# Reordering the end of a hybrid decoder's first mixer: an own buffer for the sample rows, earlier gate sums, one bias product per head, state decay on ScalarE, later state loads

**Trace summary.** One profiled execution on the slowest core, in us unless ns is written; L12 is line 12 of the kernel. 1 busy time (PEld: TensorE's weight loads), 2 busy tenths in 40 slices (PEclk: granted clock), 3 DMA queues, 4 the chain that ended last, 5 costly groups with the idle time before them and its releaser, 6 DMA issues.

```text
span 2178.4 us, 30071 instructions
## 1 busy us (share of the span) xinstructions
PE 2007.7 (92%) x10789; PEld 1648.4 (76%) x10789; DVE 1498.2 (69%) x2172; ACT 1218.9 (56%) x1609; POOL 143.4 (7%) x171
## 2 busy tenths in 40 slices
PE   7989998898799988978986999999999999999996
PEld 6774646774799988968565888888888888888875
DVE  2404644464466456556634999999999999999997
ACT  3331122432444445434223888888888888888875
POOL 2000311002000000121100000000000000000110
PEclk9999997997899999979886999999999999999998
DMA  6334664646454634477525999999999999999993
GB/s 162 118 98 129 208 208 141 223 146 219 139 191 149 211 112 131 155 252 274 209 98 195 381 369 379 376 378 382 367 379 373 389 364 383 369 385 375 372 386 116
DMA packets 236095, 560.25 MB, mean 257 GB/s; under 512 B 10662, under 2 KB 13954, under 8 KB 236006
## 3 DMA queue, kind: packets, MB, share of 16 engines
q1 hardware_dynamic: 213422, 474.87, 61.4%
q0 software_dynamic: 22592, 84.26, 11.4%
HBM read 529.57 MB, written 29.62 MB: 257 GB/s over the span
## 4 chain that ended last, share of the span: by engine, by line
PE 81%; DVE 8%; DMA 5%; ACT 2%; issue 2%; POOL 0%; DVEq 0%; ACTq 0%; POOLq 0%
PE banks L1378 9%; PE banks L1380 9%; PE banks L1379 9%; PE banks L828 6%; PE banks L829 6%; PE banks L830 6%; PE banks L796 6%; PE banks L862 5%; PE banks L1371 5%; PE banks L1369 5%; PE banks L1370 5%; PE banks L882 2%; DVE weight_parts L1784 1%; DMA arena<-in_state_hgrn 1%; PE banks L1388 1%
## 5 line engine op out<-in xcount | busy, mean ns | idle before, releaser
L2400 DVE TENSOR_TENSOR weight_parts<-arena,weight_parts 128x1024 fp32r<-128x1024 f32 x672 | 805.4, 1231 | 63.3 <-ACT weight_parts L1733 32.6
L1733 ACT ACTIVATE weight_parts<-arena 128x1024 fp32r<-128x1024 f32 x672 | 700.9, 1061 | 145.7 <-PE banks L1380 92.0
L1378 PE MATMUL banks<-weight_parts,token_parts 128*128 128x512 f32 x896 | 356.3, 398 | 7.9 <-DVE weight_parts L2400 7.9
L828 PE MATMUL banks<-token_parts,weight_parts 128*128 128x264 f32 x992 | 299.8, 302 | 57.9 <-DVE token_parts L1828 22.7
L1380 PE MATMUL banks<-weight_parts,token_parts 128*128 128x512 f32 x896 | 350.1, 391 | 0.0
L1379 PE MATMUL banks<-weight_parts,token_parts 128*128 128x512 f32 x896 | 349.6, 390 | 0.0
L1427 ACT ACTIVATE weight_parts<-arena 128x1024 fp32r<-128x1024 f32 (+1 forms) x158 | 162.0, 1035 | 252.9 <-PE banks L830 154.7
L829 PE MATMUL banks<-token_parts,weight_parts 128*128 128x264 f32 x992 | 293.4, 296 | 0.0
L830 PE MATMUL banks<-token_parts,weight_parts 128*128 128x264 f32 x992 | 293.2, 296 | 0.0
L1784 DVE TENSOR_TENSOR weight_parts<-arena,weight_parts 128x1024 fp32r<-128x1024 f32 (+1 forms) x158 | 185.6, 1196 | 146.5 <-ACT weight_parts L1427 146.3
L828 PEld LDWEIGHTS banks<-token_parts,weight_parts 128*128 128x128 f32 x992 | 199.2, 201 | 64.9 <-issue 39.3
(11 more groups left out here) (451 smaller groups left out, 2391.9 us busy)
## 6 DMA issues: line engine op xcount, KB each, us to landing
arena<-in_moe_w_gate SPq DMA_DIRECT2D x112, 1024.0 KB, 7.7
arena<-in_moe_w_up SPq DMA_DIRECT2D x112, 1024.0 KB, 7.9
arena<-in_moe_w_down SPq DMA_DIRECT2D x112, 1024.0 KB, 7.4
arena<-in_ev_w_in SPq DMA_DIRECT2D x18, 1024.0 KB, 5.1
arena<-in_cache_mem_k POOLq DMA_DIRECT2D x16, 1024.0 KB, 5.5
arena<-in_cache_mem_v POOLq DMA_DIRECT2D x16, 1024.0 KB, 5.4
arena<-in_od_w_in SPq DMA_DIRECT2D x16, 1024.0 KB, 5.6
arena<-in_ffn_w_gate SPq DMA_DIRECT2D x10, 1024.0 KB, 5.1
```

The costliest lines, as they stand in the source:

```text
L828: mm(b[:, 0:T], hi[:, part], hi_x(c), start=(c == 0), stop=False)
L1378: mm(out, xh, hi[:, cols], start=(c == 0), stop=False)
L1733: f(wr_[:, q % QRING, 0, :], quarter(q), ACT.Copy).then_inc(S("hi_made"), 1)
L2400: TT(wr_[:, q % QRING, 1, :], quarter(q), wr_[:, q % QRING, 0, :].bitcast(F32), ALU.subtract) \
```

**Old kernel.**

| what | value |
| --- | --- |
| time, median of 3 runs (range) | 2172.72 us (2170.42 to 2179.24) |
| profiled execution: its span, the one time that it has | 2178.4 us |
| PE busy | 2007.7 us (92%) |
| DVE busy | 1498.2 us (69%) |
| ACT busy | 1218.9 us (56%) |
| POOL busy | 143.4 us (7%) |
| chain that ended last | PE 81%, DVE 8%, DMA 5%, ACT 2%, issue 2% |

**Task.**

```python
def chunk_spatial_gate(u, v, ws, bs):            # 8 heads, 2 chunks of 128
    ...
    w = jnp.where(mask, ws[:, :L, :L], 0.0).astype(v.dtype)
    vc = v.reshape(b, n, L, A_HEADS, A_HEAD_DIM)
    mix = jnp.einsum('hts,bnshd->bnthd', w, vc) + bs[:, :L].T.astype(v.dtype)[None, None, :, :, None]
    return u * mix.reshape(u.shape)

def mixer_even(h, conv0, ssm0, ...):
    ...
    ya = chunk_spatial_gate(...)
    y, ssm_new = ssd_scan(xs4, dtf, a, ..., ssm0)   # the step: dec[..., None, None] * s + st
    ...
    yb = group_rmsnorm(y * jax.nn.silu(z), b_norm, B_GROUPS)
    out = jnp.concatenate([ya, yb], axis=-1) @ w_out
    return out, conv_new, ssm_new, v              # the sample tokens' v rows are an output (av_sample)
```

**Modification.** The sample rows `av_o` get a place of their own (before, they lay inside `kv_tile`, so ScalarE waited for all eight stores of keys and values). The sums of squares of the gated norm move ahead of the sample rows and the gate products, and ScalarE's squares ahead of its copies of "kv7". A head's two bias products of 128 columns become one of 256 columns, which opens the bank. The decay of the sample states goes from one GpSimd product per state to eight ScalarE copies with a scale per state. The cache loads wait for the last gate product, the first read of stored keys for all stores, and the loads of the HGRN states for the last tile of "xo0", the attention's output projection.

```diff
-        av_o = at(SC + 6336, D, NB)
+        av_o = at(SC + 16580, D, NB)
...
-            pool.wait_ge(S("exc_ready"), 1)
             for b in range(NB + 1):
-                if b < NB:
-                    pool.wait_ge(S(f"state_loaded{b % 4}"), 16 * (b // 4 + 1))
-                    g.tensor_tensor(s0[b % 4], s0[b % 4], exc[:, :, b:b + 1].broadcast_to([P, DC, P]), ALU.mult) \
-                        .then_inc(S("s0_decayed"), 1)
...
             pool.wait_ge(S("gate_done"), 1)
+            pool.wait_ge(tile_done, done(n_of("mixA", 7)))
...
-                pool.wait_ge(S("kv_stored"), 64 * (l + 1))
+                pool.wait_ge(S("kv_stored"), 128)
...
                     pool.wait_ge(S("v_cache_used"), NB)
+                    pool.wait_ge(tile_done, done(n_of("xo0", 7)))
                     for b in range(NB):
                         g.dma_start(s_raw[b], a["state_hgrn"][0, b].rearrange("h k v -> k h v")) \
...
             project_kv(7, 0), project_kv(7, 1)
+            for g in range(2):
+                for c in range(4):
+                    pe.wait_ge(S("yz_squares"), 4 * g + c + 1)
+                    last = mm(ps[:, 4 + 2 * g, 0:T], ones, HT[:, 4 * g + c, :], start=(c == 0), stop=(c == 3))
+            last.then_inc(S("gate_done"), 1)
             for half in range(2):
                 b = take(n_of("avT", half))
...
                 b = take(n_of("mixA", h))
+                mm(split(b[:, 0:TP], 2), ones[32:33, :], bsr[:, h * P:(h + 1) * P].unsqueeze(1).broadcast_to([1, 2, P]),
+                   start=True, stop=False, skip_group_check=True)
                 for j in range(2):
-                    mm(b[:, j * P:(j + 1) * P], v_tm[:, j, h * P:(h + 1) * P], wsT[:, h, :], start=True, stop=False)
-                    last = mm(b[:, j * P:(j + 1) * P], ones[32:33, :], bsr[:, h * P:(h + 1) * P], start=False, stop=True)
+                    last = mm(b[:, j * P:(j + 1) * P], v_tm[:, j, h * P:(h + 1) * P], wsT[:, h, :], start=False, stop=(j == 1),
+                              skip_group_check=True)
                 last.then_inc(tile_done, 1)
-            for g in range(2):
-                for c in range(4):
-                    pe.wait_ge(S("yz_squares"), 4 * g + c + 1)
-                    last = mm(ps[:, 4 + 2 * g, 0:T], ones, HT[:, 4 * g + c, :], start=(c == 0), stop=(c == 3))
-            last.then_inc(S("gate_done"), 1)
...
+            def decay(b_):
+
+                act.wait_ge(S(f"state_loaded{b_ % 4}"), 16 * (b_ // 4 + 1))
+                for c in range(DC):
+                    last = f(s0[b_ % 4][:, c, :], s0[b_ % 4][:, c, :], ACT.Copy, scale=exc[:, c, b_:b_ + 1])
+                last.then_inc(S("s0_decayed"), 1)
+
+            act.wait_ge(S("exc_ready"), 1)
+            decay(0), decay(1)
             act.wait_ge(S("y_ssd_done"), 8)
...
                 f(U[:, c, :], b[:, 0:T], ACT.Gelu_apprx_tanh).then_inc(empty["a"], 1)
+                if c == 3:
+                    decay(2), decay(3), decay(4)
+                if c == 5:
+                    decay(5)
...
             kv_out(4)
+            decay(6)
             kv_out(5)
+            decay(7)
...
-            kv_out(7)
-            act.wait_ge(S("kv_stored"), 128)
-            copies("avT", [av_o[:, i * 512:(i + 1) * 512] for i in range(2)], lambda b: b[0:NB, :])
             act.wait_ge(S("yz_ready"), 1)
             for c in range(DC):
                 f(HT[:, c, :], Z[:, c, :], ACT.Square).then_inc(S("yz_squares"), 1)
+            kv_out(7)
+            copies("avT", [av_o[:, i * 512:(i + 1) * 512] for i in range(2)], lambda b: b[0:NB, :])
```

**Effect.** Change in run time: -1.0%.

The kernel takes 2150.91 us (median of 4 runs, 2147.68 to 2161.66) against 2174.01 us before (the three runs above and a fourth, 2170.42 to 2179.24): ratio 0.9899, 95% interval 0.9874 to 0.9924, which is 22 us less (17 to 27). The forecast was 2148 us.

A forecast was written before the change was run, and what follows sets the result against it. The prediction took the serial chain at the mixer's end (store wait, gap, half-clock heads, sums) to set the end, plus a late weight block in the attention's output projection: 18 + 9 - 2 = 25 us saved, 2148 us, range 2137 to 2162.

The forecast's parts named there:

- The chain at the mixer's end: End of first mixer: store out of ScalarE's way, sums fill the gap, root starts at 354.3 instead of 372.6; 18 us saved.
- the fast clock because the long gap goes: Last six gate heads on TensorE: without the 6.41 us gap, the full clock instead of 0.50 was expected.
- The forecast of 8.6 us for six heads: Last six gate heads: each at most 2 x 0.48 us for products plus 0.48 for merged bias; 8.6 instead of 17.4.
- The late state loads: Attention's output projection: HGRN states loaded behind xo0 cut its 15.30 us weight wait to some 6; 9 less, 2 given back.
- The decay in ScalarE's idle time: Sample states' decay: the 64 copies go into ScalarE's idle time; no term of its own in the sum.
- The outcome that was feared: Decay copies, up to 0.4 us each, delay u and kv tiles by 25 us; later loads starve projections; about 2188 us.

**Why the prediction was right, and where its reason was wrong.**

The main cause of the measured 22 us is the end of the first mixer. With that reorder alone (own place for the sample rows, sums ahead, one bias product per head) the kernel took 2158.85 us against 2174.16, by the ratio 16.5 us less (10 to 23). The second cause is the later state loads: alone they gave 8.5 us (5.4 to 11.3). Together that is 25.0, and the interval of the whole, 17 to 27 us, holds it. What the decay on ScalarE adds or takes was not measured alone.

- **The chain at the mixer's end, forecast at 18 us.** From the end of the last projection of memory values to the reciprocal the traces have 35.7 us before and 17.9 after. Of the 17.8 us between them, 6.4 are the gap in which TensorE waited for ScalarE's sample rows, and ScalarE for a store; 2.9 are the column sums (6.47 to 3.56 us, now at the full clock); some 9.2 are the eight gate heads (3.3 + 17.4 us before, 11.5 after); 0.8 goes back in the step from there to the reciprocal, which before followed the sums and now follows the last head. The size was right.
- **Neither half does it alone.** The own place for the sample rows alone gave 3 us (2171.53), since ScalarE then waits for a weight block that lands little ahead of the store. The order alone gave 7 us (2167.88), and TensorE still waited 1.92 us for the store. Both together with the joined bias product gave 16.5; how much of that is the joined product was not measured alone.
- **The step that failed: the fast clock because the long gap goes.** The prediction put the half clock of the last six gate heads down to the gap of 6.4 us before them. With 13 matmuls of 264 columns put in the gap of the kernel before, TensorE entered the third head at the full clock, lost it in the fourth, the six heads took 15.3 us instead of 17.4, and the time was 2175.31 us against 2174.73: no gain. With the bias products made of 128 rows instead of one, the gap left in, the clock came back within the heads, the six heads took 8.1 us instead of 17.4, and the kernel took 2161.78 us, 12 us less. So it is mainly the one-row bias products that make these heads long, in two ways: the clock stays at or falls to 0.50 while they run in turn with the gate products, and at the full clock too a product starts 0.42 us behind the one before it instead of 0.22. The change halves their number, at twice the columns. In the kernel after the clock still falls with no gap, behind the sixth head; in the reorder alone it fell in the fourth, and six heads took 12.1 us instead of 9.0. The forecast of 8.6 us for six heads came out near (9.0) by luck: at the full clock a head took 1.27 us (339.96 to 341.23) and not the 1.44 of the forecast, and the half clock of the last two heads put back what that had saved. What sets the moment of the fall was not settled, nor whether it is the one row, its place or the values that matters.
- **The late state loads, forecast at 9 less 2 given back.** The weight block of the attention's output projection landed 5.0 us after its issue instead of 15.3; the projection's stretch went from 34.5 to 27.6 us (26.5 with this line alone). Nothing was given back: from the sums behind it to those behind the dense layer it is 749.54 - 536.95 = 212.6 us after and 781.86 - 568.51 = 213.3 before. So the projection gave 7 to 8 us and not 9, and the two misses of that term nearly cancel.
- **The decay in ScalarE's idle time.** The copies for one state take 2.4 us, so those for all eight some 19. VectorE waited for them twice (2.67 and 2.33 us), but no wait of TensorE in that stage grew: from 228 us to the end of the last projection of memory values it takes 105.0 us, and 104.5 to 107.2 in the seven kernels that decay on GpSimd. The outcome that was feared, copies that delay the tiles by their whole length and loads that starve the projections, did not come.

The Trainium skill ("TensorE: Matmul & The Clock Gate", Part 1: The HAM clock gate) says that the clock is throttled by default and that activity releases it. By that the half clock behind a gap is no surprise, and the run with 128-row products in place of the bias agrees: 0.50 at the end of a gap of 7.54 us. But in the six heads of the kernel before the engine's row is busy 17.00 of 17.00 us at 0.50, and only in the sums of 264 columns behind them does the clock return; a busy row alone did not release it here. The same page of the Trainium skill (HAM oscillation) names idle gaps as what bites; here filling the gap kept the clock up only into the fourth head, and the time did not fall.

**What to carry to other kernels.**

Where the granted clock is low, look at what the engine runs, not only for a gap before it: with products of 128 rows in place of the one-row matmuls that add a bias here, the eight heads and the sums behind them gave 12 us (a measure of their cost, not a remedy, since it leaves the bias out). A wait that two things end needs both moved: without the wait for the store TensorE still stood 3.00 us for a weight block, with the sums put in the gap it still stood 1.92 us for the store, and with both changed it stood for 0.28 us at most. And bulk loads that nothing needs for long belong behind the last weight block of the stage that they collide with: here one more line, a wait, gave 8.5 us.

**What the runs showed of the hardware.**

A VectorE sum of two SBUF tensors of 128 x 1024 elements took three times as long while GpSimd multiplied the next state. Timeline of the kernel before, VectorE and GpSimd, then of the kernel after, where ScalarE does the decay:

```profile
262.56 3.71 DVE L1984 TENSOR_TENSOR arena<-arena 128x1024 f32<-128x1024 f32 x1
...
263.26 1.92 POOL L599 TENSOR_TENSOR arena<-arena 128x1024 f32<-128x1024 f32 x1
```

```profile
258.38 2.45 ACT L1559 ACTIVATE arena<-arena 128x128 f32<-128x128 f32 x8 [3.12 <-DMA arena<-in_state_ssm]
...
263.48 1.23 DVE L1998 TENSOR_TENSOR arena<-arena 128x1024 f32<-128x1024 f32 x1
```

The sum lasts 3.71 us across GpSimd's 1.92, and 1.23 us without it. The Trainium skill ("SBUF — State Buffer", Who interferes with whom) has a VectorE instruction with two SBUF inputs contend with a GpSimd instruction that reads SBUF, since its second input comes through a read port that the two share; the two traces agree that they contend. It cost next to nothing here: TensorE waited for VectorE once in that stage, 0.33 us.
